# Attention's remaining sums at the head of the next slot, softplus one slot later

**Trace summary.** One profiled execution on the slowest core, in us unless ns is written; L12 is line 12 of the kernel. 1 busy time (PEld: TensorE's weight loads), 2 busy tenths in 40 slices (PEclk: granted clock), 3 DMA queues, 4 the chain that ended last, 5 costly groups with the idle time before them and its releaser, 6 DMA issues.

```text
span 2810.9 us, 38283 instructions
## 1 busy us (share of the span) xinstructions
PE 2565.4 (91%) x15274; PEld 2364.7 (84%) x15274; DVE 1166.2 (41%) x1877; ACT 881.3 (31%) x1304; POOL 1104.3 (39%) x770
## 2 busy tenths in 40 slices
PE   6998949899997999999999587799699999999998
PEld 4898936677776978999999466799699999999998
DVE  3696637765562232422223677322412222222224
ACT  3423236788882322211221121311311111111114
POOL 2545534564454565544444200333532222222223
PEclk9999969899998999999999677899899999999999
DMA  4315664323423223322222675311011111111111
GB/s 121 103 59 198 243 200 115 86 72 82 110 72 123 83 83 98 106 83 90 76 84 68 170 195 149 126 46 46 29 40 44 41 42 44 45 45 45 45 45 64
DMA packets 290436, 254.11 MB, mean 90 GB/s; under 512 B 32561, under 2 KB 254705, under 8 KB 289025
## 3 DMA queue, kind: packets, MB, share of 16 engines
q1 hardware_dynamic: 282064, 219.96, 27.3%
q0 software_dynamic: 7088, 31.15, 2.9%
q10 hardware_dynamic: 1152, 1.18, 0.1%
HBM read 195.08 MB, written 54.80 MB: 89 GB/s over the span
## 4 chain that ended last, share of the span: by engine, by line
PE 75%; DVE 9%; DMA 5%; POOL 4%; ACT 2%; issue 2%; SPq 1%; POOLq 0%; DVEq 0%; ACTq 0%
PE ps L251 22%; PE ps L252 22%; PE ps L253 22%; PE ps L982 3%; PE ps L1870 1%; PE ps L994 1%; DVE v L1932 1%; DMA mst<-mT 1%; DVE fbuf L423 1%; PE ps L1868 1%; POOL hlo L431 1%; PE ps L974 1%; DVE t L1707 1%; POOL ssum L349 1%; PE ps L970 1%
## 5 line engine op out<-in xcount | busy, mean ns | idle before, releaser
L245 POOL TENSOR_TENSOR wlo<-raw,whi 128x1024 fp32r<-128x1024 f32 x250 | 602.8, 2420 | 402.1 <-ACT whi L241 400.4
L251 PE MATMUL ps<-hhi,whi 128*128 128x384 f32 (+1 forms) x1920 | 635.8, 331 | 49.0 <-POOL hlo L2019 14.9
L252 PE MATMUL ps<-hlo,whi 128*128 128x384 f32 (+1 forms) x1920 | 631.3, 329 | 0.0
L253 PE MATMUL ps<-hhi,wlo 128*128 128x384 f32 (+1 forms) x1920 | 631.1, 329 | 0.0
L251 PEld LDWEIGHTS ps<-hhi,whi 128*128 128x128 f32 x1920 | 365.2, 190 | 54.8 <-issue 22.5
L252 PEld LDWEIGHTS ps<-hlo,whi 128*128 128x128 f32 x1920 | 365.3, 190 | 0.3 <-issue 0.2
L253 PEld LDWEIGHTS ps<-hhi,wlo 128*128 128x128 f32 x1920 | 364.9, 190 | 0.0
L241 ACT ACTIVATE whi<-raw 128x1024 fp32r<-128x1024 f32 x250 | 259.1, 1054 | 312.9 <-PE ps L253 145.6
L251 PE MATMUL ps<-hB,whi 128*128 128x288 f32 x832 | 247.3, 297 | 12.3 <-POOL lB L1316 12.3
L509 POOL TENSOR_TENSOR gl<-fbuf,gh 128x384 f32 (+3 forms) x66 | 63.9, 968 | 488.8 <-DVE gh L564 488.8
L253 PE MATMUL ps<-hB,wlo 128*128 128x288 f32 x832 | 246.4, 296 | 0.0
(11 more groups left out here) (315 smaller groups left out, 4796.6 us busy)
## 6 DMA issues: line engine op xcount, KB each, us to landing
raw<-in_ffn_w_gate SPq DMA_DIRECT2D x66, 512.0 KB, 3.8
raw<-in_ffn_w_up SPq DMA_DIRECT2D x66, 512.0 KB, 3.9
raw<-in_ffn_w_down SPq DMA_DIRECT2D x66, 512.0 KB, 3.6
raw<-in_ab_w_in SPq DMA_DIRECT2D x20, 512.0 KB, 4.1
raw<-in_ab_w_out SPq DMA_DIRECT2D x16, 512.0 KB, 3.8
raw<-in_ssm_w_glu SPq DMA_DIRECT2D x16, 512.0 KB, 3.9
dC<-co POOLq DMA_DIRECT2D x4, 1152.0 KB, 4.7
ca<-dC SPq DMA_DIRECT2D x8, 576.0 KB, 4.9
```

Of the source, the lines that this page charges most:

```text
L245: pool.tensor_tensor(wlo[:, slot(t), :], raw[:, t % 2, :], whi[:, slot(t), :].bitcast(F32), ALU.subtract).then_inc(sem("w_lo"), 1)
L251: pe.matmul(out, wh, rh, start=first, stop=False)
L252: pe.matmul(out, wh, rl, start=False, stop=False)
L253: return pe.matmul(out, wl, rh, start=False, stop=last)
```

**Old kernel.**

- median of three runs: 2803.03 us (2799.47 to 2806.88)
- the profiled execution's own time: 2812.7 us
- its span in the trace: 2810.9 us
- mean granted TensorE clock: 0.941
- TensorE busy: 2565.4 us, 91%
- VectorE busy: 1166.2 us, 41%
- ScalarE busy: 881.3 us, 31%
- GpSimd busy: 1104.3 us, 39%

**Task.**

```python
def sb_attend(q, k, v, q_pos, k_pos):
    z = jnp.einsum('bqhd,bkhd->bhqk', q, k) * (HEAD_DIM ** -0.5)
    mask = k_pos[None, :] < q_pos[:, None]
    log_stay = jnp.where(mask, jax.nn.log_sigmoid(-z), 0.0)
    log_after = lax.cumsum(log_stay, axis=3, reverse=True) - log_stay
    w = jnp.where(mask, jnp.exp(jax.nn.log_sigmoid(z) + log_after), 0.0)
    return jnp.einsum('bhqk,bkhd->bqhd', w, v)
# around it: h @ w_in, SGU mixing, @ w_out, RMSNorm, silu(h @ w_gate) * (h @ w_up) @ w_down
```

**Modification.** The remaining sums of step i are issued at the head of slot i+1, ahead of the `tri` sums, the scores and the values, and no longer between or within the dense groups of slot i. Softplus, `sphi` and `splo` are made for step i+1 in slot i, where before it was step i+2, and VectorE makes them ahead of the subtraction. The `lA` subtraction gets a function of its own, at the old place.

```diff
         def at_dve_s(dve, i):
-            n = i + 2
+            n = i + 1
             if 0 <= n < NU:
...
                 dve.tensor_copy(sphi[:, n % 2, :, 0:w], esp[:, n % 4, :, 0:w]).then_inc(sem("u_sphi"), 1)
+
+        def at_dve_o(dve, i):
             if 1 <= i <= NU and units[i - 1]["last"] and units[i - 1]["half"] == 0:
...
         def at_pool(pool, i):
-            n = i + 2
+            n = i + 1
...
         def at_pe(pe, i):
+            at_pe_rest(pe, i - 1)
             if 0 <= i < NU:
                 pe.wait_ge(sem("u_splo"), i + 1)
...
                 for i in at[:-1]:
+                    at_dve_s(dve, i)
                     at_dve_t(dve, i)
                     at_dve_c(dve, i)
+                    at_dve_o(dve, i)
+                for i in at[-1:]:
                     at_dve_s(dve, i)
-                for i in at[-1:]:
                     at_dve_t(dve, i)
                 for g in gs[0:cut1]:
                     evict_dve(dve, g)
...
                 for i in at[-1:]:
-                    at_dve_s(dve, i)
+                    at_dve_o(dve, i)
                 for g in gs[cut2:]:
                     evict_dve(dve, g)
...
-        def dense_pe(pe, g, halfway=None):
+        def dense_pe(pe, g):
...
             for j in range(count):
-                if halfway is not None and j == count // 2:
-                    halfway()
...
                 gs, at = S["groups"], S["at"]
-                for i in at[:-1]:
+                for i in at:
                     at_pe(pe, i)
-                    at_pe_rest(pe, i)
-                for i in at[-1:]:
-                    at_pe(pe, i)
-                for n, g in enumerate(gs):
-                    if at and len(gs) == 1:
-                        dense_pe(pe, g, lambda: at_pe_rest(pe, at[-1]))
-                        continue
-                    if at and n == len(gs) // 2:
-                        at_pe_rest(pe, at[-1])
+                for g in gs:
                     dense_pe(pe, g)
-                if at and not gs:
-                    at_pe_rest(pe, at[-1])
```

**Effect.** The kernel now needs 1.6% more time.

| | before | changed |
|---|---|---|
| median of four runs | 2804.95 us (2799.47 to 2808.15) | 2852.34 us (2841.36 to 2854.25) |
| ratio, 95% interval | | 1.0163 (1.0131 to 1.0195) |
| span of the profiled execution | 2810.9 us | 2852.1 us |
| TensorE busy in it | 2565.4 us | 2584.9 us |
| mean granted TensorE clock | 0.941 | 0.927 |

The changed kernel is 1.6% slower. TensorE issues the same number of instructions and yet is busy 19.5 us longer: products took longer for the same work. In whole steps, by the start of each step's `tri` sums, the loss has clear places. Steps 24 to 27, 37 to 40, 50 to 53 and 63 to 66 are the 64-column steps that go two to a slot. Steps 26 and 27 have no dense products beside them; steps 24 and 25 have some and stand in the first row of the table. Step 26 to 33 is where the first half is normalised.

The account below looks back on a forecast made before the run. The prediction took TensorE to bound the kernel where the change acts. From 2803.0 us it added 10 us for late `splo` in two-step slots and took off 3 us of saved subtraction wait: 2810 us, range 2796 to 2823 us.

Parts of the forecast that it names:

- TensorE bounds this part, and moving work within a slot brings nothing where it runs without gaps: Between 700 and 800 us TensorE is busy all 100 us; slots of 512 columns flow without gaps, so gain nothing.
- In slots with two steps the second one waits for a `splo` that GpSimd makes behind the weight split: Slots holding two 64-column steps: `splo` comes 0.8 us late in one, about 2 us where the split ends later.
- The slot from which I had read the cost: Two-step slot, split from 740.36 us: `splo` at about 743.2 us, second step's sums began at 742.40 us, 0.8 us lost.
- The sum, 10 us of cost: Seven two-step slots beside dense work, each losing about 1.5 us to the wait for `splo`, give 10 us.
- Only the slots with two steps cost: The forecast's cost lies in slots with two 64-column steps; seven beside dense work were counted, 10 us.
- 3 us of the wait for the subtraction are saved: TensorE waits 10.2 us in four waits before the remaining sums; most sits beside the first half's normalisation, so 3 us counted.
- Strongest way to the other side, 2793 us, by saving all waits for the subtraction: Wide slots without dense work save all 10.2 us, pair slots hide `splo`: about 2793 us; faster by over 0.3% had chance 0.18.

**Why the prediction was wrong.**

The main cause: softplus made one slot later, and in that slot ahead of the subtraction. With the sums moved alone the kernel took 2804.39 us and with the late softplus alone 2843.69 us, where the kernel before took 2806.83 us beside them; with both it took 2852.34 us, where the kernel before took 2804.95 us. The forecast was 2810 us, in a range of 2796 to 2823 us.

Attention has 68 steps, woven into slots with the splits of dense weights and the dense products. `splo` is the part of softplus that rounding leaves over: GpSimd makes it, and TensorE's sums of a step wait for it. Steps 37 to 41, 50 to 54 and 63 to 67 are named "the three stretches" below; they hold six of the seven slots with two 64-column steps and dense products.

- *TensorE bounds this part, and moving work within a slot brings nothing where it runs without gaps.* Right. In the wide slots with dense products (steps 33 to 37, 41 to 50, 54 to 63) the two kernels differ by 1.0 us of 189.
- *In slots with two steps the second one waits for a `splo` that GpSimd makes behind the weight split.* Right in its mechanism, and in its size partly by luck. I had put seven slots at 1.5 us, 10 us. TensorE's idle time in the three stretches rose by 10.0 us (1.8 to 11.8), but only four of their six slots waited for `splo`, 7.5 us in all. Another 4.3 us were three waits of the remaining sums for the subtraction, which the prediction did not have: the softplus, or its cast, now stood ahead of the subtraction on VectorE and took 1.2 to 2.0 us beside an operation of GpSimd. The slot from which I had read the cost was one of these: it waited 1.37 us for the subtraction and not for `splo`. With GpSimd making `splo` ahead of the weight split, both kinds of wait went or shrank, and 21.9 of the 24.9 us lost in the three stretches came back.
- *The sum, 10 us of cost.* This is the step that failed first. It priced the waits at their length and left out what they do to the products behind them. In the three stretches the granted clock fell from 0.85, 1.00 and 1.00 to 0.76 each, and the same 341 matmuls took 14.8 us longer. With the waits filled by repeated products the clock over steps 50 to 54 stayed at 1.00 and they took 22.85 us instead of 28.71 us, though TensorE had more to do. The Trainium skill ("TensorE: Matmul & The Clock Gate", section "HAM oscillation — how this bites in real kernels") states that idle gaps between bursts of matmuls send the clock back to half rate and that the products behind them pay for it. By that rule a wait costs more than its length, and the trace agrees, with 0.50 granted from 766 to 771 us behind a wait of 1.37 us. The waits in the example that the Trainium skill gives there, for a DMA, are longer than any in the three stretches; here 1.1 to 2.2 us were enough.
- *Only the slots with two steps cost.* This was the second miss. Steps 0 to 26, with few dense products or none, lost 10.5 us, where the prediction put no cost beyond one slot with two steps (24 and 25, 1.4 us). Of it 4.6 us were idle and 5.8 us longer busy time at a lower clock (0.93, before 0.97). In a slot of some 6 us the evict, softplus, cast and `splo` of the next step must now all fit, where they had two slots.
- *3 us of the wait for the subtraction are saved.* Wrong for the change as a whole. With the sums moved alone this wait fell from 10.2 to 6.7 us, and steps 0 to 67 took 1.8 us less. With softplus late too, the two waits around the normalisation (6.2 and 3.2 us) became one for `splo` (9.1 us), because VectorE makes this `sphi` too only behind a part of the normalisation. The stretch from step 26 to 33 became 3.0 us longer, nearly all by a further wait for `splo` of 2.7 us; with `splo` ahead of the weight split that wait was gone and the stretch took 57.0 us, before 57.7 us.
- *Strongest way to the other side, 2793 us, by saving all waits for the subtraction.* It did not come: even with the sums moved alone these waits were still 6.7 us of 10.2. The 2793 us are 2803.0 us less these 10.2 us; the saved waits for copied scores that it names are not in the figure.

What remains open: with `splo` ahead of the split the kernel is still 0.33% slower than before. In the profile steps 0 to 67 take 10.6 us more, 8.3 of it in steps 0 to 26 and 2.9 in the three stretches. That the loss in steps 0 to 26 comes with the late softplus is shown (with softplus early they take 134.6 to 135.1 us, late 143 to 150 us); which link of the chain is the last one there was not isolated. Nor was the late softplus tried behind the subtraction on VectorE, so the share of that order in the loss is open.

**What to carry to other kernels.**

Before a producer is made later, write down the whole chain between it and its reader in the shortest slot and in slots with several steps, in the queue order of every engine on the way; a small operation behind a long one in one engine's queue can be late by all of the long one, and so can one that runs beside it on another engine, as softplus did beside the weight split. Price a new wait of TensorE by its length and by the products behind it at half clock: here the second part was larger than the first (14.8 against 10.0 us). And where two changes come together because of a buffer count, as the moved sums and the late softplus did, try the further buffer: here the harmful half was the one that the buffer makes needless.

**What the runs showed of the hardware.**

Two or three waits of 1.1 to 2.2 us in a stretch of 28 us were enough to bring its granted clock to 0.76, in all three stretches. Around each wait stood small products, those of 64 columns at 0.11 us distance. In the kernel before, the stretches of steps 50 to 54 and 63 to 67, with no wait over 0.4 us, had 1.00, and steps 37 to 41, with one of 1.3 us, had 0.85. With small products (64 and 128 columns) issued in place of the waits, steps 50 to 54 kept 1.00.

VectorE's softplus of 128x128, with both inputs in SBUF, took 0.28 us alone and 2.04 us beside GpSimd's weight split. The changed kernel, the slot of steps 50 and 51 and, last, an operation with nothing running on GpSimd:

```profile
760.26 2.35 POOL L245 TENSOR_TENSOR wlo<-raw,whi 128x1024 fp32r<-128x1024 f32 x1 [3.66 <-ACT whi L241]
760.72 2.04 DVE L939 SCALAR_TENSOR_TENSOR esp<-tz,esp 128x128 f32<-128x128 f32 x1
...
774.52 0.28 DVE L939 SCALAR_TENSOR_TENSOR esp<-tz,esp 128x128 f32<-128x128 f32 x1
```

The one beside the split ended 0.15 us after the split did. As it now stood ahead of the subtraction, it was this operation that made the remaining sums wait 1.37 us in that slot. The Trainium skill ("GPSIMD Engine Reference", section "1. Specifications") states that GpSimd shares its SBUF interfaces with VectorE, with contention where VectorE has two inputs in SBUF; the trace agrees.
